# A mixture-of-experts kernel: the read of an expert's gathered rows moves from ScalarE's DMA queue to the weight queue, and reads 96 rows instead of 128

### What is the reference?

```python
def _moe(h, w_router, w_gate, w_up, w_down):     # h (1, 256, 1024); w_gate, w_up (8, 1024, 3584); w_down (8, 3584, 1024)
    xf = h.reshape(T, D)
    logits = jnp.einsum('td,de->te', xf, w_router)
    top_logits, top_idx = lax.top_k(logits, TOP_K)
    gates = jax.nn.softmax(top_logits, axis=-1)
    flat_e = top_idx.reshape(-1)
    flat_tok = jnp.repeat(jnp.arange(T, dtype=jnp.int32), TOP_K)
    order = jnp.argsort(flat_e)
    tok_sorted = flat_tok[order]
    xs = xf[tok_sorted]
    group_sizes = jnp.bincount(flat_e, length=N_EXPERTS)
    hid = jax.nn.silu(lax.ragged_dot(xs, w_gate, group_sizes)) * lax.ragged_dot(xs, w_up, group_sizes)
    ys = lax.ragged_dot(hid, w_down, group_sizes)
    ys = ys * gates.reshape(-1)[order][:, None]
    return jnp.zeros_like(xf).at[tok_sorted].add(ys)
```

### Which lines change?

Each of the seven reads of `expert_in` is issued by SyncE, in the weight stream between the loads 12 and 13 of the expert ahead, instead of by ScalarE between two SiLUs. The wait for the four scattering DMAs (`rows_spread`) and that for the buffer (`gathered`) move with it. The read takes the expert's own 96 rows (384 KB) instead of 128 rows (512 KB), and the zero fill covers rows 96 to 767 as 7 pieces of 96 rows instead of rows 96 to 799 as 22 pieces of 32. `SLOTS` is 7, so `SLOTS + 6` is load 13; `NE` is 8, `NT` is 2, `P` is 128.

```diff
--- before.py
+++ after.py
@@ -2919,6 +2919,14 @@
                 if e == 1:
                     sp.wait_ge(order_ready, 1)
                 expert = sp.value_load(r.expert_i[0:1, e:e + 1], min_val=0, max_val=NE - 1)
+            if i == SLOTS + 6 and e + 1 < NE:
+                if e == 0:
+                    sp.wait_ge(rows_spread, 16 * 2 * NT)
+                else:
+                    sp.wait_ge(gathered, 2 * e + 2)
+                sp.dma_start(taken[0:FIRST, :], core.expert_in[(e + 1) * FIRST:(e + 2) * FIRST, :])\
+                  .then_inc(taken_in, 16)
             sp.wait_ge(core.weights_used, used0 + n - SLOTS + 1)
             sp.dma_start(pair_slot(core, i), pair_weight(a, expert if e else 0, i))\
               .then_inc(core.landed[slot_of(core, i)], 16)
@@ -3113,11 +3121,6 @@
                     copy_turned(2 * p - 1)
                 silu_wide(g)
                 silu_wide(g + 1)
-            if e + 1 < NE:
-                act.wait_ge(rows_spread, 16 * 2 * NT)
-                if e:
-                    act.wait_ge(gathered, 2 * e + 2)
-                act.dma_start(taken, core.expert_in[(e + 1) * FIRST:(e + 1) * FIRST + P, :]).then_inc(taken_in, 16)
             silu_wide(NC * e + NC - 1)
             silu_narrow(NC - 1)
             copy_turned(NC - 3)
@@ -3635,8 +3638,8 @@
             for i in range(2):
                 sp.dma_start(core.out_norms[:, i, :], spread(a["hg_out_norm_2"][i], P)).then_inc(core.later_in, 16)
                 sp.dma_start(core.bounds[:, i, :], spread(a["hg_lower_bounds_2"][i], P)).then_inc(core.later_in, 16)
-            nothing = core.shift_rows[0:1, 0:DM].unsqueeze(0).broadcast_to([(NE * FIRST - WIDE) // 32, 32, DM])
-            sp.dma_start(core.expert_in[FIRST:NE * FIRST + 32, :].rearrange("(e s) d -> e s d", s=32), nothing)\
+            nothing = core.shift_rows[0:1, 0:DM].unsqueeze(0).broadcast_to([NE - 1, FIRST, DM])
+            sp.dma_start(core.expert_in[FIRST:NE * FIRST, :].rearrange("(e s) d -> e s d", s=FIRST), nothing)\
               .then_inc(core.empty_in, 16)
             core.load_weights(sp, everything, most=core.moe_used)
```

### Where does the old version spend its time?

The page is one execution under the profiler, slowest core; times in us unless marked ns, Lnnn a source line. Parts: engine busy times, 40 slices in busy tenths (PEclk is TensorE's granted clock), DMA queues, the critical chain, the costliest instruction groups (busy, mean ns, idle before and its releaser), DMA issues.

```text
span 1801.8 us, 25011 instructions
## 1 busy us (share of the span) xinstructions
PE 1704.4 (95%) x10932; PEld 835.7 (46%) x10932; DVE 441.2 (24%) x823; ACT 281.5 (16%) x558; POOL 202.2 (11%) x175
## 2 busy tenths in 40 slices
PE   8999999999999999999899977999998889999976
PEld 4576654456644454556444322444443334444322
DVE  3633333213662410236331000110100001011011
ACT  1210221223410100343201010110101001011011
POOL 0210000004467700034000000000000000000000
PEclk9999999999999999999899999999999999999998
DMA  9742217744225353433569999999999999999995
GB/s 329 251 136 95 82 44 227 247 156 155 94 94 187 140 210 111 143 140 122 218 238 405 409 404 410 408 404 410 403 409 408 406 410 403 409 394 405 410 404 229
DMA packets 169914, 493.47 MB, mean 274 GB/s; under 512 B 15599, under 2 KB 24192, under 8 KB 169545
## 3 DMA queue, kind: packets, MB, share of 16 engines
q1 hardware_dynamic: 161003, 469.67, 68.3%
q0 software_dynamic: 3632, 12.98, 2.0%
q10 hardware_dynamic: 5166, 9.16, 1.4%
HBM read 483.64 MB, written 13.13 MB: 276 GB/s over the span
## 4 chain that ended last, share of the span: by engine, by line
PE 78%; DMA 16%; DVE 3%; issue 1%; ACT 1%; POOL 1%; SPq 0%; ACTq 0%; DVEq 0%; POOLq 0%
PE bank L1271 24%; PE bank L2995 17%; DMA ring<-in_moe_w_up 9%; PE bank L3054 7%; PE bank L3011 7%; PE bank L1283 7%; DMA ring<-in_moe_w_down 4%; PE bank L3064 4%; PE bank L537 2%; PE bank L612 2%; PE bank L1294 1%; DMA shift_rows<-ring 1%; DMA ring<-shift_rows 1%; PE bank L1860 1%; PE bank L3027 1%
## 5 line engine op out<-in xcount | busy, mean ns | idle before, releaser
L1271 PE MATMUL bank<-ring,work 128*128 128x512 f32 (+3 forms) x1248 | 519.1, 573 | 6.0 <-DVE work L2217 2.8
L2995 PE MATMUL bank<-ring,work 128*64 128x512 f32 x1792 | 402.6, 607 | 33.9 <-DMA ring<-in_moe_w_up 33.3
L1271 PEld LDWEIGHTS bank<-ring,work 128*128 128x128 f32 x1248 | 232.2, 191 | 264.9 <-issue 243.0
L2995 PEld LDWEIGHTS bank<-ring,work 128*64 128x64 f32 x1792 | 131.5, 140 | 288.3 <-issue 287.5
L3054 PE MATMUL bank<-ring,work 128*64 128x512 f32 x896 | 201.2, 599 | 12.7 <-DMA ring<-in_moe_w_down 12.7
L3054 PEld LDWEIGHTS bank<-ring,work 128*64 128x64 f32 x896 | 63.9, 138 | 137.3 <-issue 137.3
L3011 PE MATMUL bank<-ring,work 128*32 128x256 f32 x2240 | 125.0, 380 | 0.0
L1283 PE MATMUL bank<-ring,work 128*128 128x512 f32 (+1 forms) x264 | 108.8, 567 | 0.7 <-POOL work L2594 0.7
L3179 DVE TENSOR_TENSOR work<-work,bank 64x512 f32<-64x512 f32 x56 | 38.7, 692 | 288.6 <-ACT work L3095 256.0
L3011 PEld LDWEIGHTS bank<-ring,work 128*32 128x32 f32 x2240 | 70.8, 110 | 60.8 <-issue 16.2
L3151 POOL DMA_DIRECT2D expert_rows<-work x7 | 3.6, 519 | 740.6 <-DVE work L3288 553.8
(11 more groups left out here) (431 smaller groups left out, 1389.3 us busy)
## 6 DMA issues: line engine op xcount, KB each, us to landing
ring<-in_moe_w_gate SPq DMA_DIRECT2D x56, 2048.0 KB, 19.3
ring<-in_moe_w_up SPq DMA_DIRECT2D x56, 2048.0 KB, 16.4
ring<-in_moe_w_down SPq DMA_DIRECT2D x56, 2048.0 KB, 19.1
ring<-in_w_in SPq DMA_DIRECT2D x20, 2048.0 KB, 8.4
ring<-in_w_out SPq DMA_DIRECT2D x6, 2048.0 KB, 7.8
ring<-in_dense_w_gate SPq DMA_DIRECT2D x5, 2048.0 KB, 9.5
ring<-in_dense_w_up SPq DMA_DIRECT2D x5, 2048.0 KB, 7.8
ring<-in_dense_w_down SPq DMA_DIRECT2D x5, 2048.0 KB, 7.9
```

What stands on the lines that cost most here:

```text
L1271: mm = pe.matmul(banks(j)[:, 0:width], x[:, k0 + kt, tt * P:(tt + 1) * P], w[:, kt, c0:c0 + width], start=first and n == 0, stop=last and ...
L2995: mm = pe.matmul(out[rows, :], xgT[:, half * tiles + k, 0:64], w[n][:, k, cols], start=(half == 0 and k == 0), stop=last)
```

### What were the times without the change?

| | |
|---|---|
| median of 3 executions | 1804.78 us (1803.67 to 1807.61) |
| profiled execution | 1803.67 us, span 1801.8 us |
| mean granted TensorE clock | 0.986 |
| TensorE busy | 1704.4 us, 95% |
| VectorE / ScalarE / GpSimd busy | 24% / 16% / 11% |
| weight loads of the experts | 168 of 2048 KB |
| reads of `expert_in` | 7 of 512 KB, 6.9 us from issue to landing (median) |
| writes of `expert_rows` | 7 of 384 KB, 6.5 us from issue to landing |
| zero fill of `expert_in` | 1 of 2816 KB, at 306 us |

### What was predicted before the run?

The prediction took the DMA engines to bound the kernel from 940 us to about 1780 us. Its sum was 1804.8 - 2.3 (bytes) + 0.8 (gap) = 1803.3 us, 8 times in 10 within 1800.0 to 1806.8 us.

### Faster or slower?

New time over old: 1.0068, so slower.

The changed kernel takes 1817.73 us (median of 4 executions, 1816.0 to 1819.37) against 1804.94 us before: 12.8 us or 0.7% slower, ratio 1.0068, 95% interval 1.0051 to 1.0087. The profiled execution has a span of 1815.3 us.

What follows compares the result with a forecast made beforehand.

Steps and rivals of the forecast that it cites:

- The DMA engines bound the experts, and the end follows the last landed weights: From 940 to about 1780 us, DMA share is 1.03 at 407 GB/s; in the last expert TensorE waits for weights.
- Bytes count, whoever issues them, and move at 407 GB/s: Seven reads of `expert_in` shrink by 32 rows of 4 KB, 0.92 MB together: 2.3 us saved at 407 GB/s.
- A gap of 0.5 to 1 us at the first expert: Load 13 goes about 4 us later, behind the scattered rows; one gap opens, 0.8 us in the sum, never given back.
- The strongest way to slower, drained engines and 1808.7 us: First expert's 4 us drain engines, seven reads' gaps add 2.1 us, less 2.3 us: 1808.7 us; chance of slower 0.1.
- Taking the issue off ScalarE, and the new zero fill: ScalarE's issues, 0.3 us each, lie off the path; the fill loses 0.13 MB near 306 us, gaining nothing.

### Why was the prediction wrong?

**The outcome and its cause.** 1803.3 us was forecast, with a range of 1800.0 to 1806.8 us; 1817.73 us was measured, against 1804.94 us before. The cause is the read's shape, and not its move: a read of 96 rows into 96 partitions, in the midst of weight loads that go to 128 partitions, makes its own packets and those of the weights slower (at one read a 4096-byte packet takes 331 ns in the mean of one microsecond, usually 164). Summed over all packets of the experts and divided by the 16 DMA engines, this extra packet time is 15.0 us in seven reads, in a stretch where these engines set the pace, and 2.3 us are saved on bytes. With the move alone and 128 rows the kernel took 1804.89 us, against 1804.84 us of the kernel before beside it; with the move and the same 96 rows of DRAM, but laid on 128 partitions, 1802.29 us; with 96 rows on 96 partitions in the old queue 1810.48 us.

**The DMA engines bound the experts, and the end follows the last landed weights: right.** The time is that of before, less the bytes at 407 GB/s, plus the extra packet time: 1817.6 against a measured 1817.7 us for the change, 1809.9 against 1810.5 for 96 rows in the old queue, 1802.9 against 1802.3 for the same bytes on 128 partitions, 1814.1 against 1814.6 for 64 rows on 64 partitions, 1819.5 against 1819.9 with the read among loads of 4 KB packets. With the 128 rows read as two halves it is 1.5 us off, 1828.2 against 1826.7.

**Bytes count, whoever issues them, and move at 407 GB/s: the step that failed.** The bytes were counted rightly (the same bytes on 128 partitions gave back 2.55 us, 2.3 were forecast). But the rate was held to be fixed, and extra engine time of a read was put at nothing. The rate had been read where weights and reads all go to 128 partitions, and the diff changed just that. What the runs showed in its place: the move costs nothing, and the 96-partition shape costs 15.0 us of engine time in the new place.

The dealing out of rows to DMA engines may be behind it. The Trainium skill, "SBUF — State Buffer", section "Door 1: The DMA port swizzle", has each group of eight partitions (such as 0 to 3 with 32 to 35) behind one of 16 DMA ports. The Trainium skill, "DMA: Bandwidth & Descriptors", section "The descriptor swizzle", says that in a transfer to 128 partitions each engine writes to a single port. The Trainium skill, "DMA: Bandwidth & Descriptors", section "Why a DMA increments its semaphore by 16 and not by 1", says that 96 partitions are dealt over 16 engines. I estimate from that six rows for each engine, which cannot keep to the groups that the weights keep to. The runs fit with this: 64 partitions cost nearly as much as 96 (1814.58 us), and 128 rows cost nothing as one read (1804.89 us) and 21 us as two halves (1826.67 against 1805.48 us). But which engine wrote to which partitions isn't in the trace, so shared ports are the account that fits best and not a shown one; no run separates them from another effect of the dealing out. What is shown is that the number of partitions that one DMA covers decides, and not the bytes read from DRAM, the length of the packets, the zero fill or the move.

**A gap of 0.5 to 1 us at the first expert: wrong, harmless.** SyncE had to wait there for rows that GpSimd scatters to DRAM. The last scatter was thought to take some 9 us; it had landed at the latest 7.1 us after its start (946.75 to 953.87 us). So the weight load behind it went out about 2.3 us late and not 4, and the engines' share stayed at 1.03 and above in every 5 us from 950 to 965 us. The backlog was enough.

**The strongest way to slower, drained engines and 1808.7 us: the wrong mechanism.** (Its own terms, 4 and 2.1 us more and 2.3 less than 1804.8, give 1808.6.) It looked for idle engines. No idle time appeared; the loss came with a share of 1.04 to 1.06, in the GB/s beside it (342 and 323 at one read, 387 and 401 in the same stretches before).

**Taking the issue off ScalarE, and the new zero fill: no effect, as forecast.** With the issue moved and all 128 rows read the time stays (1804.89 us), and with the new fill and 128 partitions the kernel is faster by the bytes (1802.29 us). Each read but the first also holds SyncE's queue for about 10 us, and with 128 rows that costs nothing.

**What stays open.** In SyncE's queue, between the last two gate and up loads, the 96 rows cost 15.0 us of packet time; in ScalarE's queue, issued by ScalarE's own order, 7.4 us. Queue and place differ together, so no run tells which of them does it. It isn't the 2 KB packets around the read: put among 4 KB packets it cost 16.3 us (1819.92 us). That, in the weights' own queue, the engines fall out of step and disturb each other with the next weights too, would fit with the longer dips (10 us against 5 at one read), but is only argued. The Trainium skill, "DMA: Bandwidth & Descriptors", section "Issuing engines are not separate DMA queues", says that all issuing engines share the same 16 DMA engines and that another issuer saves only issue time. With 128 rows the runs agree (1804.89 against 1804.84 us); with 96 rows the two ways differ (1817.73 against 1810.48 us), and the measurement decides, though the place differs there as well as the issuer.

### What carries over to other kernels?

Where the DMA engines bound a stretch, price a transfer by the engine time that it takes and takes from others, not by its bytes: seven small reads to 96 partitions in the weight queue saved 2.3 us of bytes here and cost 15.0 us of engine time. As the runs here have it, keep a load in such a stretch on all 128 partitions in one DMA, even if it brings rows that nobody needs, or fold the rows so that they fill 128 partitions. And read GB/s beside the DMA share: here a share that stayed while GB/s fell meant slow packets, not waiting.

### What did the runs show of the hardware that was not expected?

- A DMA of 64 or 96 rows of 4 KB to as many partitions, in SyncE's queue, slows weight loads in flight: 13.8 and 15.0 us of extra packet time in seven reads, about 2 us each, though the read of 384 KB itself is worth 0.97 us at 407 GB/s.
- Cut in two halves of 64 partitions, a read of 128 rows that costs nothing extra as one DMA (1804.89 us) costs 21 us in seven reads (1826.67 us), 3 us each.
- Writes to DRAM out of 96 partitions on GpSimd's queue (`expert_rows`, seven of 384 KB) don't show it: all 4096-byte packets of that queue take 161 ns in the mean and at most 194 ns in the changed kernel. Whether that comes from the queue or from the direction was not tried.
- The issue of a read on SyncE held its queue for 9.8 us in the median, behind weight loads still in flight (0.35 us for the first read), and this cost nothing in the kernel that reads 128 rows (1804.89 us), where the DMA share stays at 1.03.
